# Routing and attention steps reordered in a two-block kernel with eight experts

## What was changed

Routing: the normed transposes go to a buffer of their own (`mxTs`), so that `hT_high` and `hT_low` can take the split of x before the router is done. x is scaled and split in halves of 512 columns, the high half on ScalarE. The rank comparisons treat both tiles in one instruction each. The gates are computed behind the first gather; the overflow list and the scaling of x by ALPHA go into the first expert, behind its columns 7 and 3. Two lowered slots move behind the mask.

Attention: in B and the windowed attention `attend_T` waits for the exponentials and not for the reciprocal. The bias rows of the windowed projections are loaded earlier, and the scaling of x there moves behind the first rows. Branch A's log of the forget gate, the rotations and some weight splits are divided or moved by a step.

```diff
-WOVEN = (1, 2, 4, 5, 7, 9, 10, 12, 13, 14, 15)
+WOVEN = (0, 2, 4, 5, 7, 9, 10, 11, 12, 13, 14)
...
+        mxTs = both(0, 2048, KD, S)
...
             def attend_T(kind, h_, t, u, maps, src=None):
                 hand_back()
-                pe.wait_ge(*probs.nth(at, u + 1))
+                pe.wait_ge(*(probs if kind == "A" else exped).nth(at, u + 1))
...
                 for q in range(2):
+                    if first:
+                        pe.wait_ge(*xin_low.nth(at, q + 1))
                     pe.wait_ge(*psum.vacant(at, ("chosen", q)))
...
-            act.wait_ge(*route_pre.nth(a.at, 1))
-            do(tmp[:, 0:16], tmp[:, 0:16], ACT.Exp).then_inc(*route_exp.event(a.at))
-            act.wait_ge(*route_exp.last(a.at))
+            for n in range(2):
+                cols = slice(n * 512, (n + 1) * 512)
+                act.wait_ge(*xs_ready.nth(a.at, n + 1))
+                do(xins[0][:, :, cols], x[:, :, cols], ACT.Copy).then_inc(*xin_high.event(a.at))
...
             gathered()
+            act.wait_ge(*route_pre.nth(a.at, 1))
+            do(tmp[:, 0:16], tmp[:, 0:16], ACT.Exp).then_inc(*route_exp.event(a.at))
...
-                    low(1)
                     if u < 4:
                         sums(2)
-                    if u == 2:
-                        log_forget()
+                    low(1)
+                    if u in (2, 3, 4):
+                        next(forgets)
...
-                    if u in (9, 10):
-                        rotate(u - 9)
+                    if 9 <= u < 13:
+                        rotate((u - 9) // 2, (u - 9) % 2)
+                    if u in (10, 12):
...
-            low(1)
-            for n in range(2):
-                scale_x(v.at, "ln2", n)
-            dve.wait_ge(*rows.full(v.at, ("wkv", 0)))
+            dve.wait_ge(*rows.full(v.at, ("bkv", 0)))
...
             low(1)
-            chunk_in("wq", 0, lambda t: wq[:, t, 0:512])
+            scale_x(v.at, "ln2", 0)
+            low(1)
+            dve.wait_ge(*rows.full(v.at, ("bq", 0)))
...
+                if u == 5:
+                    scale_x(v.at, "ln2", 1)
...
-            lower_slot(0, 0)
...
-            shifted_rows("mxT", modc[:, 32:40], modc[:, 40:48])
-            lower_slot(0, 1)
-            lower_slot(0, 2)
-            for n in range(2):
-                scale_x(v.at, "ln3", n)
+            shifted_rows("mxT", modc[:, 32:40], modc[:, 40:48], dst=mxTs)
...
+            def lower_x(n):
+                cols = slice(n * 512, (n + 1) * 512)
+                dve.wait_ge(*xin_high.nth(v.at, n + 1))
+                tt(xins[1][:, :, cols], x[:, :, cols], xins[0][:, :, cols].bitcast(F32), ALU.subtract
+                   ).then_inc(*xin_low.event(v.at))
+            scale_x(v.at, "ln3", 0, xs_ready)
...
             ts(places, gates, 2.0, None, ALU.is_lt).then_inc(*route_in.event(v.at))
...
+            lower_x(0)
...
             pick(slice(0, 1), 0)
+            scale_x(v.at, "ln3", 1, xs_ready)
+            lower_slot(0, 0)
+            lower_x(1)
+            lower_slot(0, 1)
             gathered()
+            spread_gates()
...
+                       None if e else {3: scale_all, 7: list_over})
```

More of the change, by code:

```diff
@@ L121 @@
     "middle": [("lnc", 0), ("gconv", 0), ("gpar", 0)] + [("ln1", r) for r in LN_ROWS]
-    + [("relb", 0), ("hot", 0), ("tmask", 0)] + [("ln2", r) for r in LN_ROWS]
-    + [("wkv", 0)] + [("wq", c) for c in range(2)] + [("sink", 0)] + [("ln3", r) for r in LN_ROWS],
+    + [("relb", 0), ("hot", 0), ("tmask", 0), ("bkv", 0), ("bq", 0)] + [("ln2", r) for r in LN_ROWS]
+    + [("bq", 1), ("sink", 0)] + [("ln3", r) for r in LN_ROWS],
     "end": [("ln4", r) for r in LN_ROWS],
@@ L187 @@
     'route_pre': {'middle': 1},
+    'xs_ready': {'middle': 2},
+    'xin_high': {'middle': 2},
+    'xin_low': {'middle': 2},
     'route_exp': {'middle': 1},
@@ L763, in _ @@
                      ("up", 9, 0): [("relb", 0), ("hot", 0), ("tmask", 0)],
-                     ("down", 10, 0): [("ln2", r) for r in LN_ROWS],
-                     ("wq", 1, 1): [("sink", 0)],
+                     ("down", 10, 0): [("bkv", 0), ("bq", 0), ("ln2", "g0"), ("ln2", "b0")],
+                     ("wq", 0, 1): [("ln2", "g1")],
+                     ("wq", 1, 0): [("ln2", "b1"), ("bq", 1), ("sink", 0)],
                      ("wob", 1, 0): [("ln3", r) for r in LN_ROWS]}
@@ L1502, in _ @@
             norm_transposes("mxT", 2)
-            run(chunk(("router", 0), ("router", 0), hTs, KD, NE, 20, True))
+            run(chunk(("router", 0), ("router", 0), mxTs, KD, NE, 20, True))
             hand_back()
@@ L1514, in _, with gather @@
                stop=True).then_inc(*psum.fills(at, ("count", 0)))
-            def gather():
+            def gather(first=False):
                 pe.wait_ge(*select_ready.nth(at, 1))
                 for q in range(2):
+                    if first:
+                        pe.wait_ge(*xin_low.nth(at, q + 1))
                     pe.wait_ge(*psum.vacant(at, ("chosen", q)))
@@ L1622, in chosen @@
                     pe.wait_ge(*psum.vacated(at, ("chosen", q)))
-            gather()
+            gather(True)
             chosen()
@@ L1709, in first_norm, with high_shifted_rows @@
                     do(half, half, ACT.Identity, scale=inv[:, 0:1], bias=meanvar[:, 0, 0:1]).then_inc(*first_ready.event(a.at))
-            def high_shifted_rows(name, scale, shift, late, between=lambda q: None):
+            def high_shifted_rows(name, scale, shift, late, between=lambda q: None, dst=hT_high):
                 def raise_group(t, q):
@@ L1884, in _ @@
                     high(1)
-                    if u == 12:
+                    if u == 13:
                         root(8)
@@ L2059, in _ @@
                     late_query(u // 10)
-                if u in (8, 9, 14):
+                if u in (8, 9, 14, 15):
                     high(1)
-                if u == 11:
+                if u == 10:
                     high_tiles("woT", 1, woTs)
@@ L2653, in log_forget @@
                     dve.wait_ge(dve_done, v.count())
+                    yield
+                forgets = log_forget()
                 def spread_forget():
@@ L2734, in scale_a @@
                     dve.nop().then_inc(*rows.frees(v.at, ("gdiff", 0)))
[L2738 to L2756, removed]
@@ new lines, in rotate @@
+                def rotate(t, s):
+                    z = zCqk[:, t, s * 512:(s + 1) * 512].rearrange("p (h f) -> p h f", h=C_HEADS)
+                    t1, t2 = z[:, :, 0:64], z[:, :, 64:128]
+                    w = [work[:, i * 256:(i + 1) * 256].rearrange("p (h f) -> p h f", h=C_HEADS) for i in range(3)]
+                    cs = cos[:, t, :].unsqueeze(1).to_broadcast([P, C_HEADS, 64])
+                    sn = sin[:, t, :].unsqueeze(1).to_broadcast([P, C_HEADS, 64])
+                    tt(w[0], t1, cs, ALU.mult).then_inc(dve_done, 1)
+                    dve.wait_ge(dve_done, v.count())
+                    tt(w[1], t2, sn, ALU.mult).then_inc(dve_done, 1)
+                    dve.wait_ge(dve_done, v.count())
+                    tt(w[2], t1, sn, ALU.mult).then_inc(dve_done, 1)
+                    dve.wait_ge(dve_done, v.count())
+                    tt(t1, w[0], w[1], ALU.subtract).then_inc(dve_done, 1)
+                    dve.wait_ge(dve_done, v.count())
+                    tt(w[0], t2, cs, ALU.mult).then_inc(dve_done, 1)
+                    dve.wait_ge(dve_done, v.count())
+                    tt(t2, w[0], w[2], ALU.add).then_inc(dve_done, 1)
+                    dve.wait_ge(dve_done, v.count())
@@ L3221, in _ @@
             shifted_rows("wxT", modc[:, 16:24], modc[:, 24:32], lambda q: low(q))
-            low(1)
-            for n in range(2):
-                scale_x(v.at, "ln2", n)
-            dve.wait_ge(*rows.full(v.at, ("wkv", 0)))
-            r = R[:, rows.slot(v.at, ("wkv", 0)), :]
+            dve.wait_ge(*rows.full(v.at, ("bkv", 0)))
+            r = R[:, rows.slot(v.at, ("bkv", 0)), :]
             for t in range(NT):
                 add_row(("wkv", 0, t), r, wkv[:, t, :], width=256)
-            dve.nop().then_inc(*rows.frees(v.at, ("wkv", 0)))
+            dve.nop().then_inc(*rows.frees(v.at, ("bkv", 0)))
             for t in range(NT):
@@ L3240, in _ @@
             low(1)
-            chunk_in("wq", 0, lambda t: wq[:, t, 0:512])
+            scale_x(v.at, "ln2", 0)
+            low(1)
+            dve.wait_ge(*rows.full(v.at, ("bq", 0)))
+            r = R[:, rows.slot(v.at, ("bq", 0)), :]
+            for t in range(NT):
+                add_row(("wq", 0, t), r, wq[:, t, 0:512])
+            dve.nop().then_inc(*rows.frees(v.at, ("bq", 0)))
             dve.nop().then_inc(*zB_ready.event(v.at))
@@ L3245, in late_query @@
             def late_query(c, t):
-                dve.wait_ge(*rows.full(v.at, ("wq", 1)))
-                r = R[:, rows.slot(v.at, ("wq", 1)), c * 256:(c + 1) * 256]
+                dve.wait_ge(*rows.full(v.at, ("bq", 1)))
```

(129 more changed lines are left out.)

32 lines of the change are left out of this document (18 added, 14 removed).

## What the kernel has to compute

```python
def _forgetting_attention(q, k, v, log_f):          # branch B, in both layers
...
        s = s + jnp.transpose(Fq, (0, 2, 1))[..., None] - Fk
        p = jax.nn.softmax(jnp.where(mask, s, -jnp.inf), axis=-1)
        return jnp.einsum('bhqk,bkhd->bqhd', p.astype(v.dtype), v)
...
def swa_sink_attention(x, w_in, b_in, sinks, rel_bias, w_out):
    proj = x @ w_in + b_in
...
    p = jax.nn.softmax(jnp.concatenate([s, sink], axis=-1), axis=-1)[..., :-1]
    o = jnp.einsum('bnkgqs,bnskd->bnqkgd', p.astype(vb.dtype), vb).reshape(bsz, t, SWA_QDIM)
    return o @ w_out
...
def moe_swiglu(x, w_router, w_gate, w_up, w_down):
    logits = (xf @ w_router).astype(jnp.float32)
    top_val, top_idx = lax.top_k(logits, TOP_K)
    top_w = jax.nn.softmax(top_val, axis=-1)
    gates = jnp.einsum('nk,nke->ne', top_w, jax.nn.one_hot(top_idx, N_EXPERTS, dtype=jnp.float32))
    for e in range(N_EXPERTS):
        h = jax.nn.silu(xf @ w_gate[e]) * (xf @ w_up[e])
        out = out + gates[:, e:e + 1].astype(xf.dtype) * (h @ w_down[e])
...
# second block, second layer
x = layer_norm(ALPHA_2 * x + h, ln_g[i, 0], ln_b[i, 0])
x = layer_norm(ALPHA_2 * x + moe_swiglu(x, ...), ln_g[i, 1], ln_b[i, 1])
```

## Baseline

| | |
|---|---|
| measured time, median of 3 | 2950.98 us (2946.49 to 2953.47) |
| the profiled execution | 2955.86 us, span 2954.0 us |
| mean granted TensorE clock | 0.944 |
| TensorE products busy | 2668.4 us (90%) |
| VectorE busy | 2180.4 us (74%) |
| ScalarE busy | 1516.2 us (51%) |

### Profiler output for the unedited kernel

One profiled execution on the slowest core, in us unless ns is written; L12 is line 12 of the kernel. 1 busy time (PEld: TensorE's weight loads), 2 busy tenths in 40 slices (PEclk: granted clock), 3 DMA queues, 4 the chain that ended last, 5 costly groups with the idle time before them and its releaser, 6 DMA issues.

```text
span 2954.0 us, 36711 instructions
## 1 busy us (share of the span) xinstructions
PE 2668.4 (90%) x14052; PEld 2275.1 (77%) x14052; DVE 2180.4 (74%) x2746; ACT 1516.2 (51%) x1782; POOL 24.2 (1%) x46
## 2 busy tenths in 40 slices
PE   7988888898987889987889987789999999999997
PEld 6766678876776679877788966678888888888885
DVE  6766487778666677755577546678989889898886
ACT  2233434434334345435324334457777777777774
POOL 0000000000000000000000000000000000000000
PEclk9889999999899899988999998789999999999998
DMA  9633345576533355442105582369999998999984
GB/s 357 254 129 131 120 157 213 199 284 247 203 132 128 111 189 207 158 157 101 68 16 183 184 242 100 125 248 368 346 351 367 346 369 344 351 365 347 373 341 184
DMA packets 104753, 671.67 MB, mean 227 GB/s; under 512 B 11984, under 2 KB 12240, under 8 KB 27136
## 3 DMA queue, kind: packets, MB, share of 16 engines
q1 hardware_dynamic: 97584, 622.08, 56.8%
q0 software_dynamic: 6992, 47.19, 4.8%
HBM read 665.03 MB, written 4.19 MB: 227 GB/s over the span
## 4 chain that ended last, share of the span: by engine, by line
PE 63%; DVE 22%; ACT 7%; issue 4%; DMA 3%; PEld 2%; DVEq 0%; SPq 0%; ACTq 0%; PEldq 0%
PE bank L844 18%; PE bank L845 18%; PE bank L846 18%; DVE W_low L2167 8%; ACT W_high L1670 3%; PE bank L1252 3%; DVE work L2252 1%; PE bank L1550 1%; DMA arena<-in_w_layer 1%; DMA W<-in_w_layer 1%; DVE arena L2157 1%; DMA W<-in_w_middle 1%; DVE work L2484 1%; PEld bank L844 1%; DMA R<-in_rows_middle 1%
## 5 line engine op out<-in xcount | busy, mean ns | idle before, releaser
L2167 DVE TENSOR_TENSOR W_low<-W,W_high 128x1024 fp32r<-128x1024 f32 x426 | 496.7, 1207 | 352.6 <-ACT W_high L1670 348.8
L1670 ACT ACTIVATE W_high<-W 128x1024 fp32r<-128x1024 f32 x426 | 422.3, 1040 | 456.0 <-PE bank L846 211.8
L845 PE MATMUL bank<-W_low,arena_parts 128*128 128x512 f32 x1112 | 438.5, 394 | 0.0
L844 PE MATMUL bank<-W_high,arena_parts 128*128 128x512 f32 x968 | 390.8, 404 | 16.0 <-DVE W_low L2167 10.9
L846 PE MATMUL bank<-W_high,arena_parts 128*128 128x512 f32 x968 | 382.7, 395 | 0.0
L846 PE MATMUL bank<-hT_high,W_low 128*128 128x256 f32 x1184 | 340.6, 288 | 0.0
L844 PE MATMUL bank<-hT_high,W_high 128*128 128x256 f32 x1072 | 311.4, 291 | 20.1 <-DVE W_low L2167 12.0
L844 PE MATMUL bank<-W_high,hT_high 128*128 128x512 f32 (+3 forms) x688 | 285.8, 415 | 29.5 <-DVE W_low L2167 10.1
L845 PE MATMUL bank<-hT_low,W_high 128*128 128x256 f32 x1072 | 306.6, 286 | 0.0
L845 PE MATMUL bank<-W_low,hT_high 128*128 128x512 f32 (+4 forms) x736 | 294.0, 399 | 0.0
L846 PE MATMUL bank<-W_high,hT_low 128*128 128x512 f32 (+3 forms) x688 | 274.6, 399 | 0.0
(11 more groups left out here) (418 smaller groups left out, 4884.8 us busy)
## 6 DMA issues: line engine op xcount, KB each, us to landing
W<-in_w_layer SPq DMA_DIRECT2D x170, 1024.0 KB, 4.9
W<-in_w_expert SPq DMA_DIRECT2D x148, 1024.0 KB, 4.8
arena<-in_w_expert SPq DMA_DIRECT2D x114, 1024.0 KB, 5.0
W<-in_w_middle SPq DMA_DIRECT2D x58, 1024.0 KB, 5.0
arena<-in_w_layer POOLq DMA_DIRECT2D x40, 1024.0 KB, 6.4
consts<-in_w_expert SPq DMA_DIRECT2D x37, 1024.0 KB, 4.9
R<-in_w_expert SPq DMA_DIRECT2D x37, 1024.0 KB, 5.0
R<-in_rows_layer SPq DMA_DIRECT2D x70, 256.0 KB, 5.7
```

The costliest lines, as they stand in the source:

```text
L844: mm(bank, lhs[0], rhs[0], start=start, stop=False)
L845: mm(bank, lhs[0], rhs[1], start=False, stop=False)
L1670: do(high_slot(at, w)[:, cols], raw(at, w)[:, cols], ACT.Copy).then_inc(main_highs.filled[main_highs.slot(at, w)], 1)
L2167: tt(lows(at, w)[:, cols], raw(at, w)[:, cols], high_slot(at, w)[:, cols].bitcast(F32), ALU.subtract).then_inc(*low_ready.event(at))
```

## On the chip

Faster: a run takes 2.2% less time than it did.

The changed kernel takes 2884.98 us (median of 4, 2881.53 to 2892.07) against 2952.22 us before on the same chip (2946.49 to 2954.12): a ratio of 0.9776, with a 95% interval from 0.9758 to 0.9794.

What follows compares the result with a forecast made beforehand. The prediction took TensorE to set the end, through its waits for VectorE, with the experts bound by TensorE. Routing 12, forgetting attention 10 and local attention 5 summed to 27 us saved, so 2924 us, range 2909 to 2941.

Steps and rivals of the forecast that it cites:

- the routing: Routing: mask at about 1916, one-hot about 1920, gather's end near 1929 on the profile's clock; 12 us saved.
- the reciprocals of the forgetting attention: Forgetting attention: transposes stop waiting 20.5 us for an unneeded reciprocal; half counted, 10 us saved.
- the windowed attention: Local attention: 6.3 us of waiting for query rows and the same kind of reciprocal; 5 us saved together.
- the other moves I count as nothing: All moves of the change outside routing, forgetting attention and local attention: counted as saving nothing.
- four places at which TensorE waits: Where TensorE waits for VectorE: top-two mask 7.9 us, one-hot 8.6, forgetting attention's reciprocal 20.5, query rows 6.3.
- the reserve: Forgetting attention: only 10 us of the 20.5 us wait counted, since VectorE's weight splits remain needed.
- The way to the other side: TensorE meets VectorE's backlog, mask and gathers wait on ScalarE; nothing saved, some 10 us added, 2961 us; slower 0.04.

## Looking back

### Why the prediction was wrong

**The main cause: the order of work in the two layers, 48 of the 67 us.** With only the moves in the two layers of the first block put in (and the transposes of the windowed attention freed of the reciprocals, some 2 us) the kernel took 2903.48 us for 2951.36; with everything but these 2932.42 for 2951.28. The prediction looked for its 27 us in the routing (12 us), in the reciprocals of the forgetting attention (10 us) and in the windowed attention (5 us); some 37 of the 48 us were not in it.

**The step that failed: "the other moves I count as nothing".** The prediction priced four places at which TensorE waits and put every other moved line at nothing. Three groups of those moves were worth some 37 us.

- The largest, 21 us, was one line in the retention stage. Moved alone, it took the kernel to 2929.91 us for 2951.36. In the kernel before, VectorE ran a weight split, whose high part it still had to wait for, ahead of emptying banks that were already full; TensorE waited 7.0 us in each layer for a bank, and 5.3 and 4.6 us more at a weight product. Those waits stood in the list of TensorE's waits, 14.0 and 9.9 us in all, larger than the single waits of 7.9, 8.6 and 6.3 us that the prediction priced, and were not matched with the moved line. Behind the move they are 4.6 and 4.8 us.
- In the differential attention, sums ahead of the weight split and a log in three pieces brought 11 us alone (2940.50 for 2951.36). The transposes' wait there, 16.7 us over both layers, fell to 9.4.
- The rotations in halves, with the norm of branch A's output a step later, brought some 5 us on top of the freed transposes of the forgetting attention (2936.69 us for 2941.25).

**The forgetting attention: the reserve was about right, but by luck, as its reason was wrong.** TensorE's transposes waited 20.5 us there for reciprocals that they do not need. The prediction counted half, 10 us, because VectorE's weight splits would still be needed. With the transposes waiting for the exponentials instead, and nothing else changed, the kernel gained 10 us, 2.3 of them in the windowed attention and some 7 here. What held the rest back was no weight split but the rotation of a tile, 5.5 us in one block ahead of a bank's emptying: 11.3 us of new waits. With the rotations halved and branch A's norm a step later that wait was 1.4 us, a new one of 5.6 us came up, and the two stages took 75.7 and 75.8 us, where they had taken 82.7 in the mean without these edits: 14 us for both layers.

**The routing: the steps right, the sum 2 us too large.** Forecast 12, measured 10: the stage from the last norm to the first expert went from 49.9 to 40.1 us. Counted from the start of the stage, the mask of the two chosen experts came 5.8 us earlier (from 23.9 to 18.1), the one-hot matrix for the first gather 12.8 us earlier (its end from 34.9 to 22.1). Both were forecast so. The gather's end came only 10.2 us earlier, since from the one-hot to it now took 11.2 us and not 9: half of the scaling of x, two lowered weight slots and a split of x, then 1.65 us of waiting for ScalarE's high part. The postponed gates and list cost nothing that shows: the experts take 985.9 us before and after.

**The windowed attention: right kind, half the size.** Forecast 5, measured 11. Without the scaling of x and the late row load ahead of it, the whole 6.3 us of waiting for the query rows went (33.5 to 26.7 us from the norm to the first scores), more than the term allowed for this and the reciprocals together. The attention behind it lost 4 us, of which freeing the transposes of the reciprocals gave 2.3 by itself. The reciprocals' wait there had stood in the list too:

```profile
PE bank L1064 <- DVE small L3294: 8.3, 5, 5.2
```

**What the sum left out: the clock.** TensorE's products cost 9 us less over the kernel (2668.4 to 2659.2), with the same 14052 of them. The retention stage shows one place of such a difference. These are products of the kernel before ahead of its 7.0 us stop, at its end, and behind it (start us, duration us):

```profile
313.54 0.39 PE L844 MATMUL bank<-W_high,hT_high 128*128 128x512 f32 x1
...
323.24 1.70 PE L1170 MATMUL bank<-arena 128*128 128x256 f32 x4 [7.02 <-DVE arena_parts L2215]
...
326.02 0.63 PE L844 MATMUL bank<-W_high,hT_high 128*128 128x512 f32 x1
...
327.21 0.39 PE L844 MATMUL bank<-W_high,hT_high 128*128 128x512 f32 x1
```

Behind the stop a product of the same shape takes 0.63 us for 0.39, and then 0.39 again. Eight kernels were profiled, before, after and six with parts of the change, and each has this stage in two layers. In the ten instances with the old order, both stops (7.0 us, then 4.6 to 5.3) are followed by such a run of slow products, at a granted clock of 0.82 to 0.89 for the stage. In the six with the line moved, the stops of 2.2 and 2.4 us are followed by one in six of twelve cases: two stages have none, at a clock of 1.00 (2.4 GHz throughout) and 37.2 us; two have one, at 0.96 and 38.3 us; two have two, at 0.92 and 40.3 to 40.4 us. Layer 1 before, with the one line moved, and with the whole change, whose stops are the same as with the one line:

```profile
948.30:997.00 48.70, 36.23 (x145) 28.55 (x144) 23.72 (x42) 18.33 (x16) 0.00 (x0) 0.82 0.32 108
```

```profile
930.30:967.50 37.20, 31.76 (x145) 25.30 (x144) 24.13 (x43) 18.30 (x16) 0.00 (x0) 1.00 0.41 142
```

```profile
910.60:951.00 40.40, 34.96 (x145) 27.58 (x144) 24.14 (x43) 18.30 (x16) 0.00 (x0) 0.92 0.39 130
```

The columns are the window and its length, the busy times of TensorE's products and weight loads, VectorE, ScalarE and GpSimd, then the granted clock. On the means the stage lost 9.5 us (48.1 to 38.6), of which 2.3 in the products (35.5 to 33.2). The Trainium skill, page "TensorE: Matmul & The Clock Gate", section "A second HAM failure mode: psum-queue depth-cycling", tells of a kernel in which small idle gaps between groups of matmuls, as they cycle through banks, make the clock swing between its two levels. This trace agrees: the stages with the shorter waits for banks ran at 0.92 to 1.00, those with the longer ones at 0.82 to 0.89.

**The way to the other side**, 2961 us, was that TensorE, freed of the reciprocals, runs into VectorE's backlog at its next product. It did so, for 11.3 us, with the transposes' wait changed alone, and yet that kernel was 10 us faster. In the whole change, whose other moves thinned that backlog, this wait is 1.3 us.

### What to carry to other kernels

When a full bank waits behind work on an engine that goes through its program in order, and that work itself waits for a third engine, the bank's emptying goes first: here one moved line was worth 21 us while VectorE's busy time stayed the same (2180.4 and 2179.2 us). Price every moved line of a change by searching the list of waits for the instruction it frees, before calling it nothing: 14.0 and 9.9 us stood there for this line. And when one wait is taken away, look for the next block in the same engine's order: taking away the 20.5 us for which transposes waited for reciprocals brought some 7 us over its two stages, and 14 once the 5.5 us rotations were cut in two and the norm beside them moved.

### What the runs showed of the hardware that was not expected

- A wait costs more than its length: in the retention stage some 7 us less waiting came with 2.3 us less time in the same products, on the means of ten and six instances, and the granted clock, between 0.82 and 0.89 in the ten, was between 0.92 and 1.00 in the six. Among the six, whose waits are the same, the stage still took from 37.2 to 40.4 us as the clock differed. Nor does less waiting lift it everywhere: in the routing the waits for the mask and the gather fell from 16.5 to 6.1 us, the granted clock was 0.53 before and after, and the products took 29.66 and 30.18 us.
- The Trainium skill, page "PSUM — Partial Sum Buffer", section "Summary: rules for kernel authors", says to evacuate promptly. This case puts a price on it: a split that VectorE began at 317.94 ahead of the emptying at 320.21 was part of a 7.0 us stop of TensorE.
- Stages that no edit touched still differ between profiles: the differential stage between 81.6 and 84.4 us, the forgetting stage between 80.8 and 84.0. A difference of 3 us in one such stage of one trace shows nothing by itself.
